# Two attentions rebuilt: values as TensorE's weights, probabilities divided before they are turned, the row norm applied later

**Profiler page.** How to read it: one execution, slowest core, us unless ns; L and a number is a source line. 1 busy time by engine, 2 the same in 40 slices (tenths; PEclk the granted TensorE clock), 3 DMA queues, 4 the chain that set the end, 5 groups by cost and what they waited for, 6 DMA issues and landing times.

```text
span 2131.0 us, 21529 instructions
## 1 busy us (share of the span) xinstructions
PE 1817.9 (85%) x9073; PEld 1231.1 (58%) x9073; DVE 883.1 (41%) x1249; ACT 531.7 (25%) x875; POOL 136.7 (6%) x120
## 2 busy tenths in 40 slices
PE   4886999899999979499886888897689989998993
PEld 3664457688888846255665776685354444444440
DVE  6653552654355257144566555444341111111112
ACT  2221322443244143134354221122121111111110
POOL 0000000010010000300001221200000000000000
PEclk8986559999999999655898988997889999999997
DMA  9551002213412400800110000000529999999994
GB/s 358 207 206 65 0 1 80 80 34 95 158 60 68 159 0 0 188 1 1 59 61 0 1 1 1 1 1 6 236 80 366 393 392 396 379 396 394 395 382 178
DMA packets 120148, 313.19 MB, mean 147 GB/s; under 512 B 25712, under 2 KB 73712, under 8 KB 92272
## 3 DMA queue, kind: packets, MB, share of 16 engines
q1 hardware_dynamic: 101424, 235.59, 30.2%
q10 hardware_dynamic: 14016, 71.96, 8.3%
q0 software_dynamic: 4608, 4.21, 0.6%
HBM read 305.44 MB, written 18.87 MB: 152 GB/s over the span
## 4 chain that ended last, share of the span: by engine, by line
PE 75%; DVE 13%; ACT 5%; DMA 3%; issue 2%; SPq 1%; ACTq 1%; POOL 0%; DVEq 0%; POOLq 0%
PE bank L2146 11%; PE bank L146 9%; PE bank L148 9%; PE bank L147 9%; PE bank L2095 6%; PE bank L2164 5%; PE bank L1582 5%; PE bank L788 4%; PE bank L799 2%; PE bank L812 2%; PE bank L424 1%; PE bank L1672 1%; PE bank L1671 1%; DVE dn_c L1708 1%; DMA weight_ring<-mod_w_dram 1%
## 5 line engine op out<-in xcount | busy, mean ns | idle before, releaser
L2146 PE MATMUL bank<-weight_ring,residual_T 128*64 128x512 f32 x768 | 230.1, 603 | 1.0 <-DVE indices L2342 1.0
L2391 DVE COPY y<-bank 128x512 f32<-128x512 f32 x32 | 22.1, 692 | 331.3 <-PE bank L2164 331.3
L2146 PEld LDWEIGHTS bank<-weight_ring,residual_T 128*64 128x64 f32 x768 | 69.9, 138 | 135.3 <-issue 130.4
L146 PE MATMUL bank<-mlp_hT_hi,w_mlp_hi 128*128 128x512 f32 x352 | 138.4, 393 | 9.7 <-DVE mlp_hT_lo L455 9.7
L147 PE MATMUL bank<-mlp_hT_lo,w_mlp_hi 128*128 128x512 f32 x352 | 137.8, 391 | 0.0
L148 PE MATMUL bank<-mlp_hT_hi,w_mlp_lo 128*128 128x512 f32 x352 | 137.7, 391 | 0.0
L349 DVE TENSOR_TENSOR w_mlp_lo<-weight_ring,w_mlp_hi 128x1024 fp32r<-128x1024 f32 (+1 forms) x60 | 79.8, 1332 | 133.9 <-ACT w_mlp_hi L342 133.9
L146 PE MATMUL bank<-hT_hi,w_hi 128*128 128x512 f32 (+2 forms) x272 | 115.4, 424 | 21.1 <-DVE w_lo L349 9.0
L349 DVE TENSOR_TENSOR w_lo<-weight_ring,w_hi 128x1024 fp32r<-128x1024 f32 x60 | 72.7, 1223 | 115.2 <-ACT w_hi L342 115.2
L2164 PE MATMUL bank<-expert_down,hidden 128*64 128x512 f32 x512 | 115.4, 593 | 0.5 <-ACT hidden L2450 0.5
L2146 PE MATMUL bank<-expert_up,residual_T 128*64 128x512 f32 x256 | 115.0, 603 | 0.0
(11 more groups left out here) (413 smaller groups left out, 3442.7 us busy)
## 6 DMA issues: line engine op xcount, KB each, us to landing
expert_down<-w_down_dram ACTq DMA_DIRECT2D x64, 1024.0 KB, 13.4
weight_ring<-w_gate_dram SPq DMA_DIRECT2D x48, 1024.0 KB, 6.0
weight_ring<-w_up_dram SPq DMA_DIRECT2D x48, 1024.0 KB, 9.3
weight_ring<-mod_w_dram SPq DMA_DIRECT2D x12, 2048.0 KB, 10.9
weight_ring<-w_in_dram SPq DMA_DIRECT2D x11, 2048.0 KB, 10.6
weight_ring<-ffn_up_dram SPq DMA_DIRECT2D x20, 1024.0 KB, 7.7
expert_up<-w_gate_dram SPq DMA_DIRECT2D x16, 1024.0 KB, 12.7
expert_up<-w_up_dram SPq DMA_DIRECT2D x16, 1024.0 KB, 17.1
```

Source lines behind the costliest of these rows:

```text
L146: t.do.matmul(out, lhs[0], rhs[0], start=first, stop=False)
L2146: last = t.do.matmul(bank[half * CAP:(half + 1) * CAP, :], src[:, k, at:at + CAP], sides[half][:, k], start=k == 0, stop=k == DC - 1)
```

**Timings so far.**

| what | value |
|---|---|
| median of 3 runs | 2131.73 us (2130.89 to 2136.71) |
| the profiled execution | 2132.83 us, its span 2131.0 us |
| TensorE matmul busy | 1817.9 us (85%) |
| TensorE weight load busy | 1231.1 us (58%) |
| VectorE, ScalarE, GpSimd busy | 883.1, 531.7, 136.7 us |
| granted TensorE clock, mean | 0.874 |

**Reference program.**

```python
def first_block(...):
    z = h @ w_in[l]
    q, k, v, f_logit, u = jnp.split(z, splits, axis=-1)
    attn = _fox_attention(q, k, v, log_f)      # causal softmax with a bias of the log gates
    mixed = jnp.concatenate([attn, pool], axis=-1)
    x = x + g1 * (mixed @ w_out[l])
...
def hybrid_layer(...):
    aq = rms_norm(hs(aq), q_norm_g)
    ak = rms_norm(hs(ak), k_norm_g)
    attn = rms_norm(neighbourhood_attention(aq, ak, hs(av), rpb), attn_out_g)
    dn = bidirectional_gated_deltanet(dqkv, dz, ...)
    x = x + jnp.concatenate([attn, dn], axis=-1) @ w_out
    x = x + hierarchical_moe(rms_norm(x, ln2_g), ...)
```

**Modification.** The units are ordered by pairs of heads (a pair's four query tiles first, then the next pair). The scores of a pair are issued one behind the other, on rows 0 to 63 and 64 to 127 of the array, into two of four PSUM banks. In the first attention the causal mask is a matmul of the identity with the mask, accumulated on the scores. VectorE takes a reciprocal of each unit's sum as soon as it is there, ScalarE scales the probabilities by it, and the transposes follow. The values are weights and the turned probabilities stream, 128 columns at a time, one head into each half of the output's partitions, so the output is already turned. The norm of the second attention's rows is taken in the delta net's stage: GpSimd squares, TensorE adds over channels with a matrix of ones, ScalarE and VectorE take root and reciprocal and scale.

```diff
-UNITS = [(i, h) for i in range(TT) for h in range(HEADS)]
+UNITS = [(i, h) for pair in range(HEADS // 2) for i in range(TT) for h in (2 * pair, 2 * pair + 1)]
+PAIRS = len(UNITS) // 2
+PROBS, TURNED = 6, 4
...
     def tensor(self, t):
-        for n in range(len(UNITS) + 4):
-            if n < len(UNITS):
-                self.score(t, n)
-            if 1 <= n <= len(UNITS):
-                self.turn(t, n - 1)
-            if 2 <= n <= len(UNITS) + 1:
-                self.values(t, n - 2)
-            if n >= 3 and (n - 3) % HEADS == HEADS - 1:
-                self.turn_row(t, (n - 3) // HEADS)
+        for step in range(PAIRS + 3):
+            if step < PAIRS:
+                self.score(t, 2 * step)
+            if 3 <= step:
+                self.values(t, step - 3)
+            if 2 <= step < PAIRS + 2:
+                self.turn(t, 2 * step - 4)
+                self.turn(t, 2 * step - 3)
...
+        for half in range(2):
+            h = UNITS[n + half][1]
+            rows = slice(64 * half, 64 * half + 64)
+            last = t.do.matmul(m.bank[(n + half) % 4][:, 0:w], self.qT[rows, h // 2, i * P:(i + 1) * P], self.kT[rows, h // 2, 0:w],
+                               start=True, stop=not self.causal)
+            if not self.causal:
+                last.then_inc(S["scores"], 1)
+        if self.causal:
+            for half in range(2):
+                t.do.matmul(m.bank[(n + half) % 4][:, i * P:w], m.c("ident"), m.c("causal"), start=False, stop=True).then_inc(S["scores"], 1)
...
-        for j in range(w // P):
+        for j in range(tiles):
             for half in range(2):
-                last = t.do.matmul(o[half * DH:(half + 1) * DH, h * DH:(h + 1) * DH],
-                                   src[:, j * P + half * DH:j * P + (half + 1) * DH],
-                                   self.vt[:, j, h * DH:(h + 1) * DH], start=j == 0, stop=j == w // P - 1)
-        last.then_inc(S["values"], 1)
+                last = t.do.matmul(o[half * DH:(half + 1) * DH, i * P:(i + 1) * P], self.vt[:, j, (h + half) * DH:(h + half + 1) * DH],
+                                   self.turned[(2 * pair + half) % TURNED][:, j * P:(j + 1) * P], start=j == 0, stop=j == tiles - 1)
+                if j == tiles - 1:
+                    last.then_inc(S["values"], 1)
...
# VectorE, in the loop over units
+            if 1 <= n <= len(UNITS):
+                i, h = UNITS[n - 1]
+                v.wait_ge(S["probs"], self.first + n)
+                v.do.reciprocal(self.inverse[:, i, h:h + 1], self.total[:, i, h:h + 1]).then_inc(S["inverse"], 1)
+            if n % 2 and 0 <= n - 5 < len(UNITS):
+                self.copy_turned(v, n - 5, v.do.tensor_copy)
...
# ScalarE, in the loop over units
+                a.wait_ge(S["inverse"], self.first + n)
+                a.do.activation(p, p, ACT.Copy, scale=self.inverse[:, i, h:h + 1]).then_inc(S["scaled"], 1)
...
# first attention
-        v.step(v.do.tensor_tensor(p[:, i * P:n], p[:, i * P:n], m.c("causal"), ALU.add))
-        v.settle()
...
# delta net, TensorE, behind its second projection piece
+                bank = misc_begin(t, m, "attended")
+                for k in range(4):
+                    t.wait_ge(S["attended_square"], k + 1)
+                    last = t.do.matmul(bank, m.c("ones"), m.attended_square[k], start=k == 0, stop=k == 3)
...
# delta net, VectorE, behind the fifth piece and those that follow
+                v.do.reciprocal(self.att_tmp[1], self.att_tmp[0]).then_inc(S["inv"], 1)
...
+                v.do.scalar_tensor_tensor(out=self.att_tmp[2 + k % 2], in0=m.attended_raw[:, k, :], scalar=m.v("attn_out_g", k),
+                                          in1=self.att_tmp[1], op0=ALU.mult, op1=ALU.mult).then_inc(S["attended_y"], 1)
...
+                v.do.tensor_tensor(m.attended2[1][:, k, :], self.att_tmp[2 + k % 2], m.attended2[0][:, k, :].bitcast(F32),
+                                   ALU.subtract).then_inc(S["row_lo"], 1)
```

More of the change, by code:

```diff
@@ L66 @@
     ("ln2_g", DC), ("pool_scale", 4), ("conv_b", 2 * FC), ("conv_w", 3 * 2 * FC),
-    ("dn_conv_w", DN_TAPS * 12), ("q_gain", 1), ("k_gain", 1)))
+    ("dn_conv_w", DN_TAPS * 12), ("q_gain", 1), ("k_gain", 1), ("attn_out_g", QW // P)))
 VEC_TILES = -(-VEC_ROWS // P)
 ROW, ROW_W = rows_of((
-    ("attn_out_g", QW), ("dn_out_g", P), ("b_f", HEADS), ("router_b", 72), ("dt_bias", 8),
+    ("dn_out_g", P), ("b_f", HEADS), ("router_b", 72), ("dt_bias", 8),
     ("a_log", 8)))
@@ L195 @@
 MISC = ("rms0", "mod0", "mod1", "f_turn", "F", "F_row", "pool0", "pool1", "pool2", "pool3", "mod2",
-        "rms1", "rms2", "rms3", *(f"norm{n}" for n in range(8)), "gate_turn", "dn_norm0",
+        "rms1", "rms2", "rms3", *(f"norm{n}" for n in range(8)), "attended", "gate_turn", "dn_norm0",
         "dn_norm1", "dn_norm2", "gate_sum", *(f"dn_norm{n}" for n in range(3, 8)), "rms4", "router")
@@ L208 @@
     "pooled", "pooled_hi", "x_final", "F_rows_mm", "F_rows_v", "F_rows_a",
-    "scores", "logits", "neg_max", "probs", "turned", "turned_v", "turned_a", "values", "row_out",
-    "row_square", "row_root", "row_normed", "row_turned", "row_hi", "row_lo",
+    "scores", "logits", "neg_max", "probs", "inverse", "scaled", "turned", "turned_v", "turned_a", "values",
+    "attended", "attended_square", "attended_y", "row_turned", "row_hi", "row_lo",
     "conv_start", "gate_act", "product", "hidden_hi", "hidden_lo",
@@ L738, in copy_u, with __init__ @@
         a.do.activation(self.u[0], m.column_bank(n), ACT.Copy).then_inc(m.column_free(n), 1)
-UNITS = [(i, h) for i in range(TT) for h in range(HEADS)]
+UNITS = [(i, h) for pair in range(HEADS // 2) for i in range(TT) for h in (2 * pair, 2 * pair + 1)]
+PAIRS = len(UNITS) // 2
+PROBS, TURNED = 6, 4
 class Attention:
-    def __init__(self, m, first, name, qkv, probs_at, turned_at, outs, causal):
+    def __init__(self, m, first, name, qkv, probs_at, turned_at, causal):
         self.m, self.first, self.causal = m, first, causal
@@ L751, in __init__ @@
         self.qT, self.kT, self.vt = qkv
-        self.probs = [m.place(f"{name}_probs{i}", probs_at + i * T, T) for i in range(3)]
-        self.turned = [m.place(f"{name}_turned{i}", turned_at + i * T, T) for i in range(3)]
-        self.outs = outs
+        self.probs = [m.place(f"{name}_probs{i}", probs_at + i * T, T) for i in range(PROBS)]
+        self.turned = [m.place(f"{name}_turned{i}", at, T) for i, at in enumerate(turned_at)]
         self.neg_max, self.total, self.inverse = (m.tiny(TT, HEADS) for _ in range(3))
-        self.stats = None if causal else m.tiny(TT, 3)
@@ L758, in width @@
[L758 to L767, removed]
-    def tensor(self, t):
-        for n in range(len(UNITS) + 4):
-            if n < len(UNITS):
-                self.score(t, n)
-            if 1 <= n <= len(UNITS):
-                self.turn(t, n - 1)
-            if 2 <= n <= len(UNITS) + 1:
-                self.values(t, n - 2)
-            if n >= 3 and (n - 3) % HEADS == HEADS - 1:
-                self.turn_row(t, (n - 3) // HEADS)
+    def width(self, n):
+        return (UNITS[n][0] + 1) * P if self.causal else T
@@ new lines, in copied, with chunk @@
+    def copied(self, n):
+        return self.m.sem["turned_a" if n % 2 else "turned_v"], (self.first + n) // 2 + 1
+    def chunk(self, pair):
+        sem = self.m.sem["row_lo" if self.causal else "attended"]
+        return sem, pair + 1, self.m.bank[6 + pair % 2]
+    def tensor(self, t):
+        for step in range(PAIRS + 3):
[6 more added lines that the diff above has]
+                self.turn(t, 2 * step - 3)
@@ L781, in score @@
     def score(self, t, n):
         m, S = self.m, self.m.sem
[L783 to L789, removed]
+        i, w = UNITS[n][0], self.width(n)
+        if n >= 4:
+            t.wait_ge(S["logits"], self.first + n - 2)
@@ L791, in turn @@
     def turn(self, t, n):
         m, S = self.m, self.m.sem
[L793 to L799, removed]
+        t.wait_ge(S["scaled"], self.first + n + 1)
+        if n >= 2:
+            t.wait_ge(*self.copied(n - 2))
@@ L800, in turn, with values @@
+        for j in range(self.width(n) // P):
+            last = t.do.transpose(m.bank[4 + n % 2][:, j * P:(j + 1) * P], self.probs[n % PROBS][:, j * P:(j + 1) * P], m.c("ident"))
         last.then_inc(S["turned"], 1)
-    def values(self, t, n):
+    def values(self, t, pair):
         m, S = self.m, self.m.sem
[L804 to L809, removed]
-        for j in range(w // P):
-            for half in range(2):
-                last = t.do.matmul(o[half * DH:(half + 1) * DH, h * DH:(h + 1) * DH],
-                                   src[:, j * P + half * DH:j * P + (half + 1) * DH],
-                                   self.vt[:, j, h * DH:(h + 1) * DH], start=j == 0, stop=j == w // P - 1)
-        last.then_inc(S["values"], 1)
@@ L817, in turn_row @@
-    def turn_row(self, t, i):
-        m, S = self.m, self.m.sem
[L819 to L829, removed]
+        i, h = UNITS[2 * pair]
```

(148 more changed lines are left out.)

5 lines of the change are left out of this document (2 added, 3 removed).

**Estimate beforehand.** It took TensorE at its lower clock to bound both attentions. 24 us saved in the second, about nothing in the first and 5 added in the projections gave 2113; a one-third chance of full clock drew it to 2105 us, range 2040 to 2122.

**Outcome.** The edit saved 4.2% of the run time.

The kernel takes 2043.05 us (2039.7 to 2047.15) against 2132.69 us for the kernel before in the same comparison: a ratio of 0.9578, 95% interval 0.9555 to 0.9601, about 90 us less.

| stretch | before | after |
|---|---|---|
| first attention: first scores to first output matmul | 222.5 to 321.6: 99.1 us | 222.0 to 291.8: 69.8 us |
| MLP and what follows, to the first logits of the second attention | 566.9 us | 566.4 us |
| second attention: first logits to first projection read by ScalarE | 888.5 to 1036.5: 148.0 us | 858.2 to 939.9: 81.7 us |
| projections of the delta net, to its first token copy | 1036.5 to 1162.2: 125.7 us | 939.9 to 1072.2: 132.3 us |
| from there to the end | 968.8 us | 970.0 us |

The account below looks back on a forecast made before the run.

Parts of the forecast that it names:

- TensorE at its lower clock bounds both attentions: Both attentions: TensorE busy 92.52 of 96 and 125.91 of 134 us, with 0.50 and 0.54 of the clock granted.
- The sum at the same clock: Whole kernel, clock unchanged: all gains and costs together take 19 us off 2132, giving 2113 us.
- The branch for the full clock: Attention loops: the denser array wins the full clock for part of them, some 60 to 90 us go; chance about a third.
- The halves overlap, three lengths instead of four: Scores, second attention: second head's first matmul runs beside first head's second, 3.0 us a pair instead of 4.0.
- Values 1.9 us a pair instead of 2.1: Values, second attention: 16 matmuls of 128 columns a pair replace 32 of 64, about 1.9 us instead of 2.1.
- Causal matmuls take 16 us back: First attention: 32 causal matmuls of 128 columns, each a quarter of a score's 2.00 us, cost 16 us.
- About nothing: First attention, net: scores save 10 us, values 2, row transposes 5, and causal matmuls take 16 back.
- The norm adds 5 us in the projections: Delta net's projections: row norm returns as nine VectorE passes of 0.7 us and four matmuls with ones, 5 us added.
- Slower if the halves don't overlap and TensorE waits, 2145 us: Attentions: no overlap, a longer chain stalls TensorE each pair, causal matmuls and norm added, about 2145 us; chance of slower 0.08.

**Why the prediction missed: right direction, a third of the size.**

**The cause.** The kernel got 4.2% faster mainly because TensorE was granted its full clock for most of both attentions: 0.79 and 0.93 in place of 0.50 and 0.54. What brings it is that the score matmuls of two heads stand next to each other in TensorE's order. With one head's scores moved behind the values and all the rest of the change kept, the granted clock stayed at 0.53 and 0.51 and the kernel took 2145.47 us, 0.85% more than before the change. With them adjacent but forced to run one after the other (in the first attention with one causal matmul between), the clock was 0.66 and 0.90 and the kernel took 2072.76 us. Against the kernel before, the ratios are 1.0085, 0.9731 and 0.9578 for apart, adjacent and side by side: adjacency, which acts through the clock, is worth 3.5%, some 75 us, and running side by side another 1.5%, some 33 us. Most of the latter lies in the first attention (90.9 to 69.8 us), where the clock was lower too (0.66 against 0.79), so it is not the overlap alone. In all ten kernels measured the pattern holds for the mean over a loop: the clock was 0.64 or more in both attentions in the six with adjacent scores, and 0.57 or less in the four with them apart.

**"TensorE at its lower clock bounds both attentions": right.** At the lower clock the second attention cost 8.2 us a pair of heads, TensorE being busy 125.91 of 134 us.

**The forecast rested on an unchanged clock: this is the step that failed.** The sum at the same clock gave 2113 us, the full clock was weighed at about a third, and the forecast was 2105 with 2040 to 2122 around it. The time fell into the range, but the expected gain, 27 us, was less than a third of the 90 measured. The branch for the full clock was sized well: TensorE's time falling under VectorE's 4 us a pair and 60 to 90 us going. A pair then cost 4.05 us. That it came so near is partly luck, as VectorE did not set this pace: it was busy 57.64 of 72 us, and the chain that ended last went round through TensorE, VectorE and ScalarE, 8.09 us for two pairs. The step that failed is to have taken the lower clock as the main case and the full one as a branch.

**"The halves overlap, three lengths instead of four": the overlap was real and stronger.** Four score records took 2.08 us at the lower clock, two lengths and not three; with the heads one after the other they took 4.20. The Trainium skill, "TensorE: Matmul & The Clock Gate", section "The mechanism", says that weight loads and matmuls of different row groups overlap in the array; the trace agrees, 2.08 against 4.20 us.

**"Values 1.9 us a pair instead of 2.1": right, and without effect.** They took 1.97 at the lower clock and 1.09 at the upper. With them split into streams of 64 columns again the kernel took 2044.54 us, against 2043.05.

**"Causal matmuls take 16 us back": undersized at the lower clock.** With the scores apart and the transposes kept together they were busy 24.5 us in the first attention. TensorE was then busy 105.03 of 116 us there, against 92.52 of 96 before the change, and the stage took 110.6 us against 99.1. "About nothing" was forecast for that stage at the same clock. The causal matmuls were not tested by themselves. At the higher clock the stage took 69.8 us.

**"The norm adds 5 us in the projections": nearly.** The stretch grew from 125.7 to 132.3 us, 6.6 more; it is 132.4 with the scores apart and 126.0 in the kernel before with paired scores, which norms its rows where it did. VectorE's nine passes were put at 0.7 us each, 6.3 in all, and took 9.1; the term that was missized is the reciprocal, 3.3 us instead of 0.7, and the trace before has eight such at 3352 ns each. That this makes the difference between 5 and 6.6 us is not shown.

**"Slower if the halves don't overlap and TensorE waits, 2145 us".** Nearly that was measured with the scores apart, 2145.47 us, but by coincidence: in the stretch read, TensorE ran without a gap. Against the kernel before, at about the same clock, its first attention took 11.5 us more, its projections 6.7 us more and its second attention 8.6 us less (139.4 against 148.0). So without the adjacent scores the rest of the change was a small loss.

**What the pairing alone does.** In the kernel before, with only TensorE's order changed, the time was 2082.04 us and the clock 0.74 and 0.83. The 39 us from there to the whole change come mostly from the second attention (116.9 to 81.7 us). A pair costs 4.05 instead of 4.70 there, about 10 us over 16 pairs, and three stalls behind the row norm are gone, which held TensorE for 12.2 us together. The other 13 us or so were not taken apart.

**Open.** Why adjacency raises the clock is not settled. It needs neither two heads at once, nor longer value streams, nor the transposes kept together. Nor is it strict. With the heads one after the other the clock fell back to 0.50 from 286 to 302 us of the first attention, though the order of the work was the same. In the kernel before, regrouped with the scores apart, it was 1.00 from 928 to 944 us, behind a wait of 2.20 us. How soon it rose in the first attention differed too: within 10 us in the kernel after, some 27 us in with only the pairing added to the kernel before, some 30 with the heads one after the other, some 52 with them on the same rows. What decides this was not isolated.

**What to carry to other kernels.**

Where the granted clock of a busy stretch reads 0.50, first ask what would raise it: a new order of the same matmuls on one engine was worth 49 of 2131 us here, before any work was removed. Put matmuls that use half of the array's rows next to each other, on opposite halves (here also into different PSUM banks), and check in the trace that two take the time of one. When a forecast has a branch where the clock changes, size both and give the odds real thought: here the gain with it was three times the forecast one. Price each kind of pass from the trace at hand: the reciprocal stood there at 3352 ns.

**What was not expected of the hardware.**

- TensorE can be busy without a gap and be held at 1.2 GHz: scores, transposes, scores, values with no idle time from 941.42 to 949.23 us and 0.51 granted over the stage. In the kernel after it idles over a quarter of the time (51.85 us busy of 72) and has 0.93. The Trainium skill, "TensorE: Matmul & The Clock Gate", section "What's actually happening", says that activity releases the throttle. Here the same pieces of work, by their order alone, did or did not: 0.93 with the two heads' scores adjacent, 0.51 with them apart.
- Four transposes of 128 columns on either side of the values or all eight together made no measurable difference (2036.28 us, interval of the ratio 0.9532 to 0.9595, against 0.9555 to 0.9601).
- The kernel before was not at the lower clock all through: in its second attention the clock was 0.50 up to 990 us and then rose for a short time, as this stretch of it shows.

```profile
1000.00:1010.00 10.00, 8.46 (x63) 4.20 (x62) 5.84 (x10) 3.08 (x8) 0.00 (x0) 0.74 0.01 2
```
